# Layer 0's last sixteen modulation chunks inside its attention core, one pair of banks for scores, mask ahead of normalising

## The chip, the core and the metric

The kernel runs on one NeuronCore of a Trainium2 chip. A core has TensorE (PE in the profile: matmuls, with its weight loads shown as PEld), VectorE (DVE), ScalarE (ACT), GpSimd (POOL) and SyncE (SP, which here issues all DMAs). They run side by side, each through its own queue in order, and wait for each other by semaphores. Matmul results land in PSUM, eight banks of 512 fp32 columns. The metric is the time of one execution on the device in microseconds (us), the median of several runs.

## What is computed

One step of a four-layer trunk over 512 latent and 128 context tokens of 1024 channels, all in float32. Layers 0 and 3 mix tokens by windowed attention with a sink logit, layer 1 by pooling, layer 2 by a Fourier transform; every layer ends in a gated convolutional FFN. Each layer takes six modulation vectors from the conditioning through a 1024 x 6144 matrix:

```python
def ada_mods(cond, w, b):
    cond = cond.reshape(-1, D_MODEL)
    mod = (jax.nn.silu(cond) @ w + b)[:, None, :]
    return jnp.split(mod, 6, axis=-1)

def attend_block(qb, keys, values, masks, sink):
    ...
        s = jnp.einsum('bqkgd,bskd->bkgqs', qb, kp).astype(jnp.float32) * scale
        if mk is not None:
            s = jnp.where(mk, s, NEG_INF)
    ...
        m = jnp.maximum(m, jnp.max(s, axis=-1))
    denom = jnp.exp(sink_f - m)
    ...
        p = jnp.exp(s - m[..., None])
        denom = denom + jnp.sum(p, axis=-1)
        out = out + jnp.einsum('bkgqs,bskd->bqkgd', p.astype(vp.dtype), vp).astype(jnp.float32)
    out = out / jnp.moveaxis(denom, -1, 1)[..., None]

def trunk(...):
    ...
        sh1, sc1, g1, sh2, sc2, g2 = ada_mods(cond, ada_w[i], ada_b[i])
        h = modulate(rmsnorm(x, norm_mix[i]), sh1, sc1)
    ...
        x = x + g1 * mix
        h = modulate(rmsnorm(x, norm_ffn[i]), sh2, sc2)
        x = x + g2 * conv_ffn(h, ffn_w_in[i], ffn_conv_w[i], ffn_conv_b[i], ffn_w_out[i])
```

A query block of 128 tokens sees its own block, one block on each side and the 128 cached keys; the context block sees only itself.

## The kernel before

**Units.** All large products run as units: 128 output channels over all 644 token columns, each fp32 product made from three products of split operands (high x high, low x high, high x low), twice 322 columns wide (`unit`, matmuls at L457; the first two units of a norm are interleaved by `unit_pair`, L480). ScalarE makes the high part of the next weights (L803), VectorE the low part (L1057). Units alternate between banks 0-1 and 2-3. An attention layer has 12 units for Q, K and V, then its attention core, then 8 units for W_o.

**Modulation chunks.** A layer's modulation matrix is cut into 24 chunks of 256 columns, 1 MB each, in two buffers `ada_w`. For each chunk PE multiplies it with the conditioning into bank 6 (`ada_multiply`, L541), VectorE copies the row out (`ada_copy`, L1068), PE turns it into columns in bank 7 (`ada_turn`, L552), and VectorE adds the bias (`ada_add`, L1075). Layers 1 to 3 get theirs during the FFN of the layer before. Layer 0 makes chunks 0 to 7 at the start, chunks 8 to 19 behind its twelve QKV units and chunks 20 to 23 behind the first four W_o units. The first norm needs only chunks 0 to 7.

**The attention core.** Forty items w: five token blocks (0 to 3 latent, 4 the context) times eight tiles of two heads. Blocks 1 and 2 have 512 keys, blocks 0 and 3 have 384 real ones (block 3 is masked over the full 512), the context block 128. The steps of an item are: scores by PE (L620 over the tokens, L623 over the cache); mask and maximum by VectorE, per head (L1265, then L1270); exponential and its sum by ScalarE (L923, L925); normalising by VectorE (L1279, L1280, one scale per head, L1282); transposes of the probabilities by PE into banks 4 and 5 (L635); copy out by ScalarE (L935); product with the values by PE (L649) into bank 6 or 7; the split into high (ScalarE, L941) and low (VectorE, L1289). Scores of item w lie in banks 0-1 or 2-3 by its parity. The order is written out by hand, and each engine goes through it in order:

```python
for w in range(w0, w0 + 42):        # PE
    scores(w); values(w - 2); turn(w - 1)
for w in range(w0, w0 + 42):        # ScalarE
    exps(w); out_hi(w - 2); turned(w - 1)
for w in range(w0, w0 + 43):        # VectorE
    normed(w - 1); masked(w); out_lo(w - 3)
```

(the bounds at both ends are left out here). `scores(w)` waits until both heads' maxima of item w-2 are made, `masked(w)` for its scores and for the transposes of item w-2, `normed(w-1)` for both exponentials, `turn(w-1)` for each head's scale.

**SP's queue.** SP issues the loads in the order in which they are written: in layer 0 a weight unit and a chunk in turn, each when its buffer is free; then the two cache outputs; then the FFN's loads.

## Time and profile before

| | |
|---|---|
| median of 3 runs | 2988.97 us (2988.23 to 2990.68) |
| span of the profiled execution | 2988.2 us |
| PE busy | 2801.6 us (94%), 19936 matmul instructions |
| PE weight loads busy | 2645.5 us (89%) |
| DVE busy | 1607.8 us (54%) |
| ACT busy | 1184.5 us (40%) |
| POOL busy | 109.7 us (4%) |
| DMA queue q1 | 277.93 MB, 27.0% of 16 engines |
| chain that ended last | PE 86%; DVE 6%; ACT 6%; issue 2%; DMA 1% |

The profiled execution's span lies 0.8 us under the median of the runs. Busy time is a share of the whole span and mixes stages: the two attention cores (about 187 to 343 us and 2287 to 2443 us) look unlike the rest. What sets the time of a stage is read from its own chain and waits.

### The profile page before, as it was taken

The numbers are of one execution on the slowest core, as the hardware profiler recorded it, in microseconds if no ns is written. First come the engines' busy times: TensorE is split into PE (matmuls) and PEld (weight loads), VectorE is DVE, ScalarE is ACT, GpSimd is POOL, SyncE is SP. The second block draws the span as 40 slices with busy tenths as digits, with TensorE's granted clock in tenths as the row PEclk, the third lists the DMA queues.
The fourth block names the chain that finished last, engine by engine and source line by source line (L and its number), as shares of the span: only waits on it lengthen the run. The fifth ranks groups of instructions, "written<-read, shape, count | busy, mean of one in ns | idle before, by whom it ended". The sixth has DMA issues, their size and how long they took to land.

```text
span 2988.2 us, 51513 instructions
## 1 busy us (share of the span) xinstructions
PE 2801.6 (94%) x19936; PEld 2645.5 (89%) x19936; DVE 1607.8 (54%) x2878; ACT 1184.5 (40%) x2042; POOL 109.7 (4%) x71
## 2 busy tenths in 40 slices
PE   5977799999998999999989999999998779999999
PEld 4965699999998999999969999999997569999999
DVE  2667556625644664366342665366367754663662
ACT  2347445414423552243232543244234754541441
POOL 1000010000002000000201000000100001000000
PEclk7989899999999999999989999999998989999999
DMA  6410133323320332333201332333121002221222
GB/s 233 181 64 1 50 125 134 137 74 135 136 93 33 138 134 103 123 133 130 66 24 57 120 134 100 111 134 127 63 78 36 1 15 61 78 84 64 73 85 74
DMA packets 62431, 279.67 MB, mean 94 GB/s; under 512 B 7392, under 2 KB 9568, under 8 KB 49632
## 3 DMA queue, kind: packets, MB, share of 16 engines
q1 hardware_dynamic: 62304, 277.93, 27.0%
q8 instruction: 86, 1.41, 0.2%
q14 instruction: 41, 0.34, 0.0%
HBM read 274.74 MB, written 3.16 MB: 93 GB/s over the span
## 4 chain that ended last, share of the span: by engine, by line
PE 86%; DVE 6%; ACT 6%; issue 2%; DMA 1%; SPq 0%; POOL 0%; DVEq 0%; ACTq 0%
PE ps L457 73%; ACT prob L923 3%; PE ps L541 3%; PE ps L480 3%; PE ps L743 1%; PE ps L552 1%; DVE prob L1265 1%; DVE prob L1282 1%; PE ps L502 1%; DMA ada_w<-in_ada_w 1%; ACT stat L925 1%; PE ps L680 1%; PE ps L649 1%; PE ps L510 1%; PE ps L635 1%
## 5 line engine op out<-in xcount | busy, mean ns | idle before, releaser
L457 PE MATMUL ps<-h_hi,w_hi 128*128 128x322 f32 x3392 | 799.8, 317 | 7.2 <-DVE w_lo L1057 4.1
L457 PE MATMUL ps<-h_lo,w_hi 128*128 128x322 f32 x3392 | 784.8, 313 | 0.0
L457 PE MATMUL ps<-h_hi,w_lo 128*128 128x322 f32 x3392 | 780.6, 312 | 0.0
L803 ACT ACTIVATE w_hi<-w_raw 128x1024 fp32r<-128x1024 f32 (+1 forms) x288 | 325.5, 1130 | 1037.1 <-PE ps L457 921.1
L457 PEld LDWEIGHTS ps<-h_hi,w_hi 128*128 128x128 f32 x3392 | 569.6, 190 | 34.0 <-issue 28.4
L457 PEld LDWEIGHTS ps<-h_lo,w_hi 128*128 128x128 f32 x3392 | 577.4, 190 | 0.0
L457 PEld LDWEIGHTS ps<-h_hi,w_lo 128*128 128x128 f32 x3392 | 577.0, 190 | 0.0
L1057 DVE TENSOR_TENSOR w_lo<-w_raw,w_hi 128x1024 fp32r<-128x1024 f32 (+1 forms) x288 | 377.3, 1310 | 67.6 <-ACT w_hi L803 65.9
L1177 DVE SCALAR_TENSOR_TENSOR x<-ps,mods,x 128x321 f32<-128x321 f32 (+5 forms) x264 | 99.9, 435 | 537.1 <-PE ps L457 537.1
L457 PE MATMUL ps<-f_hi,w_hi 128*128 128x322 f32 x1408 | 325.1, 312 | 0.0
L457 PE MATMUL ps<-f_hi,w_lo 128*128 128x322 f32 x1408 | 324.5, 312 | 0.0
L457 PE MATMUL ps<-f_lo,w_hi 128*128 128x322 f32 x1408 | 323.2, 311 | 0.0
L1357 DVE SCALAR_TENSOR_TENSOR conv_out<-u_pad,conv,conv_out 128x644 f32<-128x644 f32 x176 | 156.6, 890 | 208.7 <-ACT conv_out L1003 208.7
L457 PEld LDWEIGHTS ps<-f_hi,w_hi 128*128 128x128 f32 x1408 | 237.9, 190 | 2.5 <-issue 2.5
L457 PEld LDWEIGHTS ps<-f_hi,w_lo 128*128 128x128 f32 x1408 | 238.4, 190 | 0.0
L457 PEld LDWEIGHTS ps<-f_lo,w_hi 128*128 128x128 f32 x1408 | 237.9, 190 | 0.0
L998 ACT ACTIVATE u_pad<-scaled 128x512 f32<-128x512 f32 x352 | 178.4, 555 | 132.1 <-DVE scaled L1164 132.0
L1164 DVE TENSOR_TENSOR scaled<-ps,rstd 128x644 f32<-128x644 f32 x200 | 164.6, 823 | 96.2 <-PE ps L457 91.6
L438 POOL TENSOR_TENSOR sq_sum<-sq_sum,sq 128x644 f32<-128x644 f32 x56 | 107.3, 1916 | 2397.3 <-ACT sq L825 2301.9
L1003 ACT ACTIVATE conv_out<-u_pad,conv 128x644 f32<-128x644 f32 x176 | 163.0, 926 | 39.8 <-ACT u_pad L998 39.3
L1359 DVE SCALAR_TENSOR_TENSOR conv_out<-u_pad,conv,conv_out 128x644 f32<-128x644 f32 x176 | 156.6, 890 | 24.0 <-DVE conv_out L1357 5.5
L923 ACT ACTIVATE prob<-prob,stat 128x512 f32<-128x512 f32 (+2 forms) x160 | 100.6, 629 | 99.0 <-DVE stat L1270 99.0
(119 smaller groups left out, 2533.1 us busy)
## 6 DMA issues: line engine op xcount, KB each, us to landing
ada_w<-in_ada_w SPq DMA_DIRECT2D x96, 1024.0 KB, 5.5
w_raw<-in_w_in SPq DMA_DIRECT2D x176, 512.0 KB, 3.6
w_raw<-in_w_out SPq DMA_DIRECT2D x64, 704.0 KB, 4.0
w_raw<-in_w_qkv SPq DMA_DIRECT2D x24, 512.0 KB, 5.1
w_raw<-in_w_o SPq DMA_DIRECT2D x16, 512.0 KB, 3.8
w_raw<-in_w_fnet SPq DMA_DIRECT2D x8, 512.0 KB, 3.6
x<-in_x SPq DMA_DIRECT2D x1, 2576.0 KB, 15.5
out_y<-x SPq DMA_DIRECT2D x8, 322.0 KB, 3.7
```

The lines of the kernel that those rows point to most:

```text
L438: pool.tensor_tensor(sq_sum[:], sq_sum[:], sq[kk % 2][:], ALU.add).then_inc(sq_added, 1)
L457: mm = pe.matmul(ps[:, 2 * par + hf, 0:NH], w[par][:, kk, :], b[:, hf * NH:(hf + 1) * NH], start=(kk == 0 and n == 0), stop=(kk == k - 1 a ...
L480: mm = pe.matmul(ps[:, 2 * s + hf, 0:NH], w[s][:, kk, :], b[:, kk, hf * NH:(hf + 1) * NH], start=(kk == 0 and n == 0), stop=(kk == KT - 1 ...
L803: act.activation(w_hi[par][:, 0:k, :], w_raw[par][:, 0:k, :], ACT.Copy).then_inc(hi_made, 1)
L923: act.activation(prob[w % 2][hd][:, lo:hi], prob[w % 2][hd][:, lo:hi], ACT.Exp, bias=st[:, 1:2], scale=HD ** -0.5, accum_out=st[:, 2:3])
L998: op = act.activation(u_pad[par][:, at + 1:at + 1 + n], scaled[par][:, at:at + n], ACT.Identity, bias=scaled[par][:, SH0 + cnd:SH0 + cnd + 1])
L1003: act.activation(conv_out[par][:], u_pad[par][:, 1:NT + 1], ACT.Identity, bias=conv[:, v, 3:4] if isint else conv[:, bass.ds(v, 1), 3], sc ...
L1057: dve.tensor_tensor(w_lo[par][:, 0:k, :], w_raw[par][:, 0:k, :], w_hi[par][:, 0:k, :].bitcast(F32), ALU.subtract).then_inc(lo_made, 1)
L1164: dve.tensor_tensor(halves(scaled[par][:]), product(par), halves(rstd[:]), ALU.mult).then_inc(taken[par], 1)
L1177: op = dve.scalar_tensor_tensor(xt, ps[:, 2 * par + bank, col:col + n], gt, xt, ALU.mult, ALU.add)
L1357: own.link(dve.scalar_tensor_tensor(conv_out[par][:], u_pad[par][:, 0:NT], cw(0), conv_out[par][:], ALU.mult, ALU.add))
L1359: dve.scalar_tensor_tensor(conv_out[par][:], u_pad[par][:, 2:NT + 2], cw(2), conv_out[par][:], ALU.mult, ALU.add).then_inc(conv_done, 1)
```

## The change

Layer 0's chunks 8 to 23 are no longer made behind units. They are made inside layer 0's attention core, one at the end of each odd item: chunk 8 + (w-1)/2 on items 1, 3, ... 31 (counted from the core's first), each with the turn of the chunk before; VectorE copies and adds one item later. Banks 6 and 7 are then needed by chunks during the core, so the value products move to banks 2 and 3, and scores of all items lie in banks 0 and 1; `scores(w)` now waits for the maxima of item w-1. On VectorE `masked(w)` stands ahead of `normed(w-1)`. SP loads chunks 8 and 9 with units 2 and 3, and chunks 10 to 23 behind the cache outputs, which themselves are now issued behind unit 13 and ahead of unit 14. Bank use and VectorE's order change in layer 3's core as well. No arithmetic changes, nor the number of instructions.

```diff
@@ sync
                 for n in range(MIX_UNITS[kind]):
                     if n >= 2:
                         load_units(u0 + n, 1)
-                    if layer == 0 and FIRST_CHUNKS + n < NCH:
-                        load_chunk(FIRST_CHUNKS + n, n % 2, chunk_rows(FIRST_CHUNKS + n))
-                if kind == "attn":
-
-                    sp.wait_ge(qk_ready, 10 * (a + 1))
...
+                    if layer == 0 and n in (2, 3):
+                        load_chunk(FIRST_CHUNKS + n - 2, n % 2, chunk_rows(FIRST_CHUNKS + n - 2))
+                    if kind == "attn" and n == 13:
+                        sp.wait_ge(qk_ready, 10 * (a + 1))
+                        sp.wait_ge(qkv_out, 12 * (a + 1))
...
+                        if layer == 0:
+                            for c in range(FIRST_CHUNKS + 2, NCH):
+                                load_chunk(c, c % 2, chunk_rows(c))
@@ tensor
-                    first_layers_chunk(0)
-                    for n in range(1, 12):
...
-                        first_layers_chunk(n)
...
-                    if layer == 0:
-                        ada_turn(FIRST_CHUNKS + 11)
-                        pe.wait_ge(ada_done, FIRST_CHUNKS + 12)
                     sum_heads(layer, 9)
...
-                        if w - w0 >= 2:
-                            pe.wait_ge(max_made, 2 * (w - 1))
+                        if w - w0 >= 1:
+                            pe.wait_ge(max_made, 2 * w)
...
-                            out = ps[:, 2 * (w % 2) + hd, :]
+                            out = ps[:, hd, :]
...
-                                mm = pe.matmul(ps[HD * hd:HD * hd + HD, 6 + w % 2, 0:P], v,
+                                mm = pe.matmul(ps[HD * hd:HD * hd + HD, 2 + w % 2, 0:P], v,
...
                         if 1 <= w - w0 <= 40:
                             turn(w - 1)
+                        c = chunk_of_work(layer, w)
+                        if c is not None:
+                            ada_multiply(c, c % 2, c // 2)
+                            if c > FIRST_CHUNKS:
+                                ada_turn(c - 1)
+                    if layer == 0:
+                        ada_turn(NCH - 1)
                     pe.wait_ge(ol_made, 40 * (a + 1))
                     for n in range(12, 20):
                         unit(u0 + n, n % 2, KT, h_tiles, None, (u0 + n) // 2)
-                        if layer == 0 and FIRST_CHUNKS + n < NCH:
-                            ada_multiply(FIRST_CHUNKS + n, n % 2, (FIRST_CHUNKS + n) // 2)
-                        if layer == 0 and 12 < n <= NCH - FIRST_CHUNKS:
-                            ada_turn(FIRST_CHUNKS + n - 1)
@@ vector
                     for w in range(w0, w0 + 43):
+                        if w < w0 + 40:
+                            masked(w)
                         if 1 <= w - w0 <= 40:
                             normed(w - 1)
-                        if w < w0 + 40:
-                            masked(w)
                         if w - w0 >= 3:
                             out_lo(w - 3)
+                        c = chunk_of_work(layer, w - 1)
+                        if c is not None:
+                            ada_copy(c)
+                            if c > FIRST_CHUNKS:
+                                ada_add(c - 1, 0, CT * (c - 1))
```

In the instruction order below, line numbers are those of each kernel: L635, L620, L623 and L649 of before are L628, L613, L616 and L642 of the change, and L1265, L1270, L1279, L1280, L1282, L1289 are L1255, L1260, L1269, L1270, L1272, L1279.

PE in layer 0's core, an item of 512 keys before: the end of one item's transposes (L635), then the scores of the next (L620, L623), then its value products (L649).

```order
596 L635 MATMUL ps<-ident,prob01 128x128 [waits pt_made,p_ready]
597 L635 MATMUL ps<-ident,prob01 128x128 x3
598 L620 MATMUL ps<-qkv 128x384 [waits qk_ready,max_made]
599 L623 MATMUL ps<-ck,qkv 128x128
600 L620 MATMUL ps<-qkv 128x384
601 L623 MATMUL ps<-ck,qkv 128x128
602 L649 MATMUL ps<-probT00,v_tok 64x128 [waits pt_made,ol_made]
```

PE at such a place in the changed kernel, after an odd item.

```order
602 L628 MATMUL ps<-ident,prob01 128x128 [waits pt_made,p_ready]
603 L628 MATMUL ps<-ident,prob01 128x128 x3
604 L548 MATMUL ps<-ada_w0,cond_act 32x256 [waits ada_row,ada_in0]
605 L548 MATMUL ps<-ada_w0,cond_act 32x256 x7
606 L559 MATMUL ps<-pick,ada_rows 128x2 [waits ada_done,ada_row]
607 L559 MATMUL ps<-pick,ada_rows 128x2
608 L613 MATMUL ps<-qkv 128x384 [waits qk_ready,max_made]
609 L616 MATMUL ps<-ck,qkv 128x128
610 L613 MATMUL ps<-qkv 128x384
611 L616 MATMUL ps<-ck,qkv 128x128
612 L642 MATMUL ps<-probT00,v_tok 64x128 [waits pt_made,ol_made]
```

The multiply of a chunk and the turn of the one before stand between the transposes and the next scores; the order of scores, values and transposes is unchanged.

VectorE in layer 0's core before: the low half of an older item (L1289), normalising (prob10, prob11), then the mask of the next item (prob00, prob01).

```order
275 L1289 TENSOR_TENSOR h_lo<-ps,h_hi 128x128 [waits oh_made]
276 L1279 TENSOR_TENSOR stat<-stat 128x2 [waits exp_made]
277 L1280 RECIPROCAL stat<-stat 128x2 [waits dve_own]
278 L1282 TENSOR_SCALAR prob10<-prob10,stat 128x512 [waits dve_own]
279 L1282 TENSOR_SCALAR prob11<-prob11,stat 128x512
280 L1265 ISA prob00,stat<-ps,band 128x512 [waits s_done,t_done]
281 L1265 ISA stat 128x1
282 L1270 TENSOR_SCALAR stat<-stat,neg_sink 128x1 [waits dve_own]
283 L1265 ISA prob01,stat<-ps,band 128x512 [waits s_done]
284 L1265 ISA stat 128x1
285 L1270 TENSOR_SCALAR stat<-stat,neg_sink 128x1 [waits dve_own]
```

VectorE at such a place in the changed kernel, on an even item of layer 0 (the first head's mask stands just above).

```order
262 L1255 ISA prob01,stat<-ps,band 128x512 [waits s_done]
263 L1255 ISA stat 128x1
264 L1260 TENSOR_SCALAR stat<-stat,neg_sink 128x1 [waits dve_own]
265 L1269 TENSOR_TENSOR stat<-stat 128x2 [waits exp_made]
266 L1270 RECIPROCAL stat<-stat 128x2 [waits dve_own]
267 L1272 TENSOR_SCALAR prob10<-prob10,stat 128x512 [waits dve_own]
268 L1272 TENSOR_SCALAR prob11<-prob11,stat 128x512
269 L1279 TENSOR_TENSOR h_lo<-ps,h_hi 128x128 [waits oh_made]
270 L1064 COPY ada_rows<-ps 128x256 [waits ada_col,ada_mm]
271 L1071 TENSOR_TENSOR mods0<-ps,ada_bias 128x4 [waits ada_col]
272 L1255 ISA prob10,stat<-ps,band 128x512 [waits s_done,t_done]
```

The mask of an item now stands ahead of the normalising of the item before, and the chunk's copy and add stand behind both.

## Rows read from the trace of the kernel before

**Rows 1.** Chain that ended last, 236 to 250 us: shares of the chain by line

```profile
by line: ACT prob L923 34.6%; DVE prob L1265 17.1%; DVE prob L1282 14.7%; issue 14.0%; DVE stat L1270 6.4%; ACT stat L925 5.5%; DVE stat L1280 5.1%; DVE stat L1279 3.7%; DVE stat L1265 0.5%
```

**Rows 2.** Waits, 187 to 343 us: who for whom, total us, times, longest us

```profile
DVE prob L1265 <- PE ps L623: 0.7, 1, 0.7
```

**Rows 3.** Timeline, VectorE, one item: start us, length us, instruction [idle before]

```profile
236.86 0.68 DVE L1265 CUSTOM_DVE_ANT_0 prob<-ps,band 128x512 f32<-128x512 f32 x1
...
238.44 0.21 DVE L1270 TENSOR_SCALAR stat<-stat,neg_sink 128x1 f32<-128x1 f32 x1
238.57 0.28 DVE L1289 TENSOR_TENSOR h_lo<-ps,h_hi 128x128 fp32r<-128x128 f32 x1
239.76 0.17 DVE L1279 TENSOR_TENSOR stat<-stat 128x2 f32<-128x2 f32 x1 [0.91 <-ACT stat L925]
...
240.16 0.88 DVE L1282 TENSOR_SCALAR prob<-prob,stat 128x512 f32<-128x512 f32 x2
240.96 0.69 DVE L1265 CUSTOM_DVE_ANT_0 prob<-ps,band 128x512 f32<-128x512 f32 x1
```

**Rows 4.** Timeline, TensorE, the same stretch: eight transposes, then scores over 512 keys

```profile
233.82 0.86 PEld L635 LDWEIGHTS ps<-ident,prob 128*128 128x128 f32 x8 [0.17 <-issue]
...
234.84 0.31 PEld L620 LDWEIGHTS ps<-qkv 64*128 64x128 f32 x4 [0.17 <-issue]
234.84 0.92 PE L620 MATMUL ps<-qkv 64*128 64x384 f32 x4
...
235.60 0.39 PE L623 MATMUL ps<-ck,qkv 64*128 64x128 f32 x4
```

**Rows 5.** Timeline, items of other widths: blocks 0, 3 and the context

```profile
216.19 0.75 DVE L1282 TENSOR_SCALAR prob<-prob,stat 128x384 f32<-128x384 f32 x2
...
216.85 0.55 DVE L1265 CUSTOM_DVE_ANT_0 prob<-ps,band 128x384 f32<-128x384 f32 x1
...
220.47 0.68 DVE L1265 CUSTOM_DVE_ANT_0 prob<-ps,band 128x512 f32<-128x512 f32 x1
...
312.26 0.71 PE L620 MATMUL ps<-qkv 64*128 64x256 f32 x4
...
324.12 0.28 DVE L1265 CUSTOM_DVE_ANT_0 prob<-ps,band 128x128 f32<-128x128 f32 x1
...
326.38 0.48 DVE L1282 TENSOR_SCALAR prob<-prob,stat 128x128 f32<-128x128 f32 x2
...
326.78 0.28 DVE L1265 CUSTOM_DVE_ANT_0 prob<-ps,band 128x128 f32<-128x128 f32 x1
```

**Rows 6.** Timeline, an early item at the lower clock: scores and the mask after them

```profile
200.58 1.23 PE L620 MATMUL ps<-qkv 64*128 64x256 f32 x4
...
202.37 0.56 DVE L1265 CUSTOM_DVE_ANT_0 prob<-ps,band 128x384 f32<-128x384 f32 x1 [0.75 <-PE ps L623]
```

**Rows 7.** Timeline, the head sums once a QKV unit, layer 0 and layer 3

```profile
158.22 1.17 PE L502 MATMUL ps<-two_heads,sq 128*128 128x2 f32 x10
...
168.59 1.17 PE L502 MATMUL ps<-two_heads,sq 128*128 128x2 f32 x10
...
2254.57 1.17 PE L502 MATMUL ps<-two_heads,sq 128*128 128x2 f32 x10
...
2263.36 1.17 PE L502 MATMUL ps<-two_heads,sq 128*128 128x2 f32 x10
```

**Rows 8.** Timeline, behind the last QKV unit, layer 0 and layer 3

```profile
173.36 1.07 PE L541 MATMUL ps<-ada_w,cond_act 128*32 128x256 f32 x16
...
180.17 2.29 PE L502 MATMUL ps<-two_heads,sq 128*128 128x2 f32 x10 [3.26 <-DVE mods L1075]
...
2280.41 1.73 PE L502 MATMUL ps<-two_heads,sq 128*128 128x2 f32 x10 [2.87 <-DVE qkv L1221]
```

**Rows 9.** Windows: length, busy of PE, PEld, DVE, ACT, POOL, clock, DMA share, GB/s

```profile
300.00:320.00 20.00, 11.78 (x124) 9.32 (x124) 14.78 (x57) 14.98 (x49) 0.00 (x0) 1.00 0.01 2
320.00:330.00 10.00, 5.84 (x52) 3.68 (x51) 6.83 (x42) 6.96 (x34) 0.00 (x0) 0.93 0.00 0
```

More of the change, by code:

```diff
@@ L310, in build, with chunk_of_work @@
         WORK = [(nb, tile) for nb in range(5) for tile in range(KT)]
+        def chunk_of_work(layer, w):
+            c = FIRST_CHUNKS + (w - 1) // 2
+            return c if layer == 0 and w % 2 and FIRST_CHUNKS <= c < NCH else None
         block = ctx.enter_context(nc.Block())
```

36 lines of the change are left out of this document (10 added, 26 removed).

## The prediction

> **What bounds the kernel now.** I read the waits of layer 0's attention core first, then its chain, then one item in order of time, and last the matmul stages beside it. Almost all of the span is TensorE multiplying units of weights; only the two attention cores (some 156 us each, 40 items each) are bound by something else, and the change works there. In the core's chain of waits ScalarE's exponential (L923) and VectorE's mask (L1265) and normalising scale (L1282) alternate, and no PE line is among the costly ones [rows 1]. The reader should see why in the rows of one item: VectorE sits idle for 0.91 us until the exponentials are done, normalises item w-1, and only then masks item w, after which ScalarE starts again; mask to mask is 240.96 - 236.86 = 4.10 us [rows 3]. PE's scores are ready long before: in the whole core VectorE waited for scores once, 0.7 us [rows 2]. Outside the cores, PE is the bound, and layer 0's chunks lie openly on it: QKV units come every 168.59 - 158.22 = 10.37 us in layer 0 and every 2263.36 - 2254.57 = 8.79 us in layer 3, which has no chunks [rows 7].
>
> **What the removals give.** One chunk (sixteen multiplies and the turn of the one before) costs 10.37 - 8.79 = 1.58 us of PE. Chunks 10 to 18 stand between QKV units and are on the path: 9 x 1.58 = 14.2. Chunks 8 and 9 stand before unit 2, where PE waits for VectorE's w_lo anyway, so I give them nothing. Behind unit 11 layer 0 goes from 173.36 (chunk 19) to 180.17 (the sums of the last tile), held by the chunk's chain of copy, turn and add, which is 6.8 us; in layer 3 the same place is the 0.5 us of transposes left and the idle 2.87 us, about 3.4: another 3.4 saved [rows 8]. Four chunks between W_o units: 4 x 1.58 = 6.3. Together 14.2 + 3.4 + 6.3 = 23.9 us saved. The DMAs move too: the loads of chunks 10 to 23 now stand behind the two cache writes on SP's queue and ahead of units 14 to 19. Each chunk has two buffers and comes due every second item, so a load has four items, over 16 us, while chunks were fed every 10.37 us before beside a weight unit; and the last is issued when chunk 21 is done (item 27), thirteen items before unit 14 is wanted. I price SP at nothing; if that cover went, each late load would cost a few us.
>
> **What the core pays.** TensorE's program order per item stays: scores(w), values(w-2), transposes(w-1), and now on every odd item a chunk. VectorE's is now mask(w), normalise(w-1). So mask(w+1) needs scores(w+1), these stand on PE behind the transposes of w-1, and those need the normalising of w-1, which stands on VectorE behind mask(w). That is one closed loop per item. Before it was open: scores(w), for the mask behind the normalising of w-1, were issued ahead of those transposes. A second pair of banks would not open it; the order does it. The scores' new wait, for both maxima of the item before, is met early, since the transposes behind which they stand come later.
>
> One turn of the loop, with 512 keys (384 of tokens, 128 cached): mask start to the second head's last scalar operation 238.44 - 236.86 = 1.58, and 0.13 until the next instruction can start; normalising 239.76 to 241.04 = 1.28; together 2.99 of VectorE [rows 3]. Then the second head's four transposes, half of 0.86 = 0.43, and 0.16 until the scores start (234.84 - 234.68); scores of 1.15 from 234.84 to 235.99 [rows 4]. For the two handovers I take 0.15, an estimate: VectorE to PE 0.05, PE to VectorE 0.1, ends 0.05 and 0.3. Sum 2.99 + 0.59 + 1.15 + 0.15 = 4.88 against 4.10: **+0.78** for each of 16 items. Both heads' scores count in full, because their weight loads go out together (four in 0.31 us [rows 4]); if head 0 were done 0.3 earlier, the loop would be 0.3 shorter, the low end.
>
> Eight items of block 3 multiply over 256 token keys instead of 384: scores shorter by 0.92 - 0.71 = 0.21, one transpose less per head 0.11 [rows 4, 5]: 4.56, **+0.46**. Eight items of block 0 are like them, and mask 384: two masks at 0.55 for 0.68, two scales at 0.75 together for 0.88, so 0.39 less again, 4.17 against 220.47 - 216.85 = 3.62 [rows 5]: **+0.55**. The eight context items mask 128 keys: masks 0.28 and scales 0.48 make VectorE's part 2.99 - 0.80 - 0.40 = 1.79; one transpose, the gap and short scores some 0.9 more: 2.7 at full clock against 2.66 now [rows 5], and about 3.2 where the clock is at its lower level; I take **+0.3**, ends 0 and 0.6. Sum: 12.5 + 3.7 + 4.4 + 2.4 = 23.0 us. The core's first three items run at the lower clock: scores to mask took 1.79 us there (200.58 to 202.37) [rows 6] against 1.04 as reckoned above, and the transposes also double; this is on the loop now, about +2, ends 0 and 5. So a core without chunks grows by **25 us** (layer 3).
>
> In layer 0 each chunk stands between the transposes and the next scores, inside the loop: 16 x 1.58 = 25.3, and about 1.5 more for the two at the lower clock, together 27; layer 0's core grows by **52 us**. VectorE's copy (and its add) for a chunk is covered: it is queued behind the normalising, where VectorE now waits 4.88 - 2.99 = 1.9 us for PE. ScalarE is not near the loop, since each exponential is done over 3 us before its normalising. Moving the value banks costs nothing.
>
> Net: 25 + 52 - 23.9 = **+53 us** on a profiled execution of 2988.2, which is 0.8 under the median, hence 3042 us.
>
> One rule bears on this. The row of the scores' weight loads starts at 234.84 with the scores themselves, 0.16 behind the transposes' last weight load: over an unmet wait nothing was pulled ahead [rows 4]. The Trainium skill (TensorE: Matmul & The Clock Gate, Step-by-step: what each phase is for) says that PE can pull weight loads ahead of running matmuls while matmuls stay in program order. By it the 0.16 could vanish here and the sum would be 80 x 0.16 = 13 us less; by the row nothing of it vanishes.
>
> **Rivals.** (a) *Open loop, faster.* If scores(w+1) could run ahead of the transposes, or PE's part were under 4.10 - 2.99 = 1.11 us, items would stay at 4.10 or fall, and chunks would ride in PE's idle time: 2989 - 23.9 = 2965, or less. The point from which it decides is that 1.11; the rows give 1.89. 6 in 100.
> (b) *Half hidden.* Heads finish apart, handovers are short, and part of a chunk is covered: loop 4.5 instead of 4.88 (64 x 0.35 = 22 less) and chunks at 1.1 (8 less): 3012. 13 in 100.
> (c) *The clock falls.* In 300 to 320 PE was 0.59 busy and kept 1.00; in 320 to 330 it was 0.58 busy, with weight loads at 3.68 of 10 instead of 9.32 of 20, and the mean granted clock was 0.93, falling to the lower level, 1.2 GHz [rows 9]. With items stretched, block 3 of layer 3 has 11.78 / 20 x 4.10 / 4.56 = 0.53. If the clock falls in blocks 1 to 3 there, scores and transposes on the loop take about 1.3 us more: 24 x 1.3 = 31 us, 3073. The Trainium skill (same page, What's actually happening) has the low rate as the default, which activity releases; it leans to this case, and the row at 0.59 against it. 13 in 100.
> (d) *The change does little:* +53 and -24 cancel through a loop near 4.2 us: within 0.2%, 3 in 100.
>
> **How the numbers follow.** My forecast, the closed loop with chunks in it, 3020 to 3065, has 65 in 100 and the time 3042. The range needs 8 in 10: it takes in the forecast's bounds (handovers 80 x 0.15 = 12 either way, context and start 8), the nearer half of (b) and of (c): 3014 to 3072. About 0.2% is what a measurement of this kernel can tell from no change. Faster by more 0.06, within 0.03, slower 0.91.
>
> **What would show it.** Right: in the core, mask to mask 4.9 us in blocks 1 and 2 of layer 3, and 4.9 and 6.5 in turn in layer 0; VectorE idle before L1255 until PE's scores, in nearly all of 80 items, some 1.6 us each; ScalarE idle more; QKV units at 8.8 us in layer 0. Wrong: VectorE idle before the normalising until ScalarE, as now; a core of layer 3 no longer than 156 us; or SP's loads as what the chunks wait for. If layer 3's core grows by much more than 25 us, look at the granted clock there.

## The result, and the profile after

The changed kernel takes 3059.81 us (median of four runs, 3057.82 to 3066.29) against 2989.16 us for the kernel before on the same chip: a ratio of 1.0238, with a 95% interval of 1.0223 to 1.0252. It is slower by 70.6 us. The forecast was slower by 53 us, and 3059.81 lies within its range of 3014 to 3072.

The page of the changed kernel's profiled execution begins with the span, then the busy time, share of the span and instruction count of each engine, the granted clock in 40 slices, and the shares of the chain that ended last:

```profile
span 3058.0 us, 51514 instructions
...
PE 2835.4 (93%) x19936; PEld 2665.6 (87%) x19936; DVE 1606.1 (53%) x2878; ACT 1195.1 (39%) x2042; POOL 109.6 (4%) x71
...
PEclk9989799999999999999999999999998879999999
```

The number of multiplies is what it was, and the span is longer by 3058.0 - 2988.2 = 69.8 us. The digits of the clock at slices 3 to 5 and 31 to 33 are where the two attention cores stand. To see where the 69.8 us are, I cut both spans at the same places, namely at the first scores of a core, and where the chain that ended last enters and leaves the W_o units behind it:

| stretch | before | after | difference | forecast |
|---|---|---|---|---|
| start to layer 0's core | 187.0 | 168.9 | -18.1 | -17.6 |
| layer 0's core | 156.0 | 219.0 | +63.0 | +52 |
| layer 0's W_o units | 66.7 | 59.4 | -7.3 | -6.3 |
| layer 3's core | 155.6 | 189.1 | +33.5 | +25 |
| layer 3's W_o units | 59.9 | 58.8 | -1.1 | 0 |

Before rounding the sum is +69.9. What lies outside these five stretches moved a little and cancels: 2.0 us longer between layer 0's W_o units and layer 3's core (1.5 of it ahead of layer 1's first units, where the mean granted clock is 0.87 instead of 0.90), and 2.0 us shorter behind layer 3's W_o units (clock 0.93 instead of 0.86). What the change took out came back as forecast. What it put in cost more than forecast, in both cores by about the same amount, 8.5 and 11 us.

The first place to look is who waits for whom in layer 3's core, which has no chunks, so that only the order is new there. These are waits of the changed kernel from 2326 to 2515 us (engine and line waiting, engine and line waited for: total us, times, longest us):

```profile
PEld ps L628 <- DVE prob L1272: 68.3, 39, 2.6
...
DVE prob L1255 <- PE ps L616: 58.7, 31, 3.6
DVE prob L1255 <- PE ps L613: 9.2, 8, 1.9
...
PEld ps L613 <- issue: 7.2, 36, 0.3
```

Before, VectorE's mask waited for scores once in a core [rows 2]. Now it waits in 31 + 8 = 39 of 40 items, 67.9 us in all, and TensorE's transposes (L628) wait in 39 of 40 items for the normalising scale (L1272). Two engines that wait for each other in all items but one, each for an instruction that the other issues behind its own wait, are what a closed loop looks like in this view.

One item at full clock shows the loop turning once (changed kernel, timeline of layer 3's core, a few of its rows; start, length, instruction, and in brackets the idle time before it and its releaser):

```profile
2392.31 0.69 DVE L1255 CUSTOM_DVE_ANT_0 prob<-ps,band 128x512 f32<-128x512 f32 x1 [1.76 <-PE ps L616]
...
2394.42 0.88 DVE L1272 TENSOR_SCALAR prob<-prob,stat 128x512 f32<-128x512 f32 x2
...
2394.96 0.86 PEld L628 LDWEIGHTS ps<-ident,prob 128*128 128x128 f32 x8 [2.00 <-DVE prob L1272]
...
2395.98 0.92 PE L613 MATMUL ps<-qkv 64*128 64x384 f32 x4
...
2396.74 0.39 PE L616 MATMUL ps<-ck,qkv 64*128 64x128 f32 x4
...
2397.26 0.69 DVE L1255 CUSTOM_DVE_ANT_0 prob<-ps,band 128x512 f32<-128x512 f32 x1 [1.76 <-PE ps L616]
```

Mask to mask it is 2397.26 - 2392.31 = 4.95 us, where it was 4.10 [rows 3]. The 0.91 us in which VectorE had waited for the exponentials [rows 3] are gone, as the change's order must make them, and 1.76 us of waiting for scores stand in their place.

The chain that ended last, from 2392 to 2412 us, by line, says the same of who sets the pace:

```profile
by line: DVE prob L1255 25.8%; PE ps L628 21.9%; PE ps L613 18.2%; DVE prob L1272 9.9%; DVE stat L1260 8.5%; PE ps L616 6.6%; issue 4.3%; DVE stat L1270 3.6%; DVE stat L1269 1.6%; DVE stat L1255 0.8%
```

ScalarE, the first name in this view before [rows 1], is not in it. TensorE, which was not in it, has 21.9 + 18.2 + 6.6 = 46.7%.

In layer 0 a chunk stands in every second turn (changed kernel, timeline of layer 0's core):

```profile
255.18 0.69 DVE L1255 CUSTOM_DVE_ANT_0 prob<-ps,band 128x512 f32<-128x512 f32 x1 [1.36 <-PE ps L616]
...
258.86 1.07 PE L548 MATMUL ps<-ada_w,cond_act 128*32 128x256 f32 x16
...
260.39 0.92 PE L613 MATMUL ps<-qkv 64*128 64x384 f32 x4
...
261.67 0.69 DVE L1255 CUSTOM_DVE_ANT_0 prob<-ps,band 128x512 f32<-128x512 f32 x1 [3.30 <-PE ps L616]
...
266.62 0.69 DVE L1255 CUSTOM_DVE_ANT_0 prob<-ps,band 128x512 f32<-128x512 f32 x1 [1.36 <-PE ps L616]
```

The item with the chunk takes 261.67 - 255.18 = 6.49 us and the next 266.62 - 261.67 = 4.95. The chunk's multiplies and its turn stand from 258.86 until the scores' start at 260.39, between the transposes and the scores that VectorE waits for, and cost 6.49 - 4.95 = 1.54 us each time.

### The profile page after: what moved, and what is told of

The parts are those of the page before. It is cut to its first block, busy times and chain, and to the rows that moved or that the text cites. A ratio compares the mean times of both kernels' runs of the same rounds, so it can differ in the third digit from the quotient of the medians.

```text
span 3058.0 us, 51514 instructions
## 1 busy us (share of the span) xinstructions
PE 2835.4 (93%) x19936; PEld 2665.6 (87%) x19936; DVE 1606.1 (53%) x2878; ACT 1195.1 (39%) x2042; POOL 109.6 (4%) x71
## 4 chain that ended last, share of the span: by engine, by line
PE 88%; DVE 8%; issue 1%; ACT 1%; DMA 1%; SPq 0%; POOL 0%; DVEq 0%; ACTq 0%
PE ps L464 71%; PE ps L548 3%; DVE prob L1255 3%; PE ps L487 3%; PE ps L628 3%; PE ps L613 2%; PE ps L739 1%; PE ps L559 1%; DVE prob L1272 1%; DVE stat L1260 1%; PE ps L509 1%; DMA ada_w<-in_ada_w 1%; PE ps L616 1%; PE ps L676 1%; PE ps L517 1%
## 5 line engine op out<-in xcount | busy, mean ns | idle before, releaser
L1053 DVE TENSOR_TENSOR w_lo<-w_raw,w_hi 128x1024 fp32r<-128x1024 f32 (+1 forms) x288 | 377.1, 1309 | 59.9 <-ACT w_hi L799 58.2
L1349 DVE SCALAR_TENSOR_TENSOR conv_out<-u_pad,conv,conv_out 128x644 f32<-128x644 f32 x176 | 156.5, 889 | 208.7 <-ACT conv_out L999 208.7
L628 PE MATMUL ps<-ident,prob 128*128 128x128 f32 x480 | 80.4, 309 | 115.5 <-DVE prob L1272 115.5
L628 PEld LDWEIGHTS ps<-ident,prob 128*128 128x128 f32 x480 | 57.1, 151 | 140.5 <-DVE prob L1272 138.2
```

The source lines that it names most:

```text
L628: mm = pe.transpose(ps[:, 4 + hd, b * P:(b + 1) * P], prob[w % 2][hd][:, b * P:(b + 1) * P], ident[:])
L1053: dve.tensor_tensor(w_lo[par][:, 0:k, :], w_raw[par][:, 0:k, :], w_hi[par][:, 0:k, :].bitcast(F32), ALU.subtract).then_inc(lo_made, 1)
L1349: own.link(dve.scalar_tensor_tensor(conv_out[par][:], u_pad[par][:, 0:NT], cw(0), conv_out[par][:], ALU.mult, ALU.add))
```

## The experiments

The theory: a core is set by a loop through the program orders of VectorE and TensorE, and the chunk is dear because it stands in that loop. Its rivals: the shared pair of score banks is what holds the scores back; the chunk costs its PE time wherever it stands; the lengthening is the granted clock's doing. All ratios are against the kernel before on the same chip. Line numbers differ from kernel to kernel by a few lines. What a row is can be told from its names: `prob<-ps,band` is the mask.

### The old VectorE order in the changed kernel

```diff
                     for w in range(w0, w0 + 43):
-                        if w < w0 + 40:
-                            masked(w)
                         if 1 <= w - w0 <= 40:
                             normed(w - 1)
+                        if w < w0 + 40:
+                            masked(w)
```

> The changed kernel with VectorE's order of before (normalise w-1, then mask w); chunks in the core and one pair of score banks stay. Theory (the loop is closed by the order of VectorE and PE, not by the banks): scores of an item are again issued ahead of the transposes on which the normalising waits, so layer 3's core is back at 4.10 us per item and 156 us; in layer 0 PE has 0.87 us between the end of scores (235.99) and the next mask (236.86), so a chunk of 1.58 lengthens each of 16 odd items by 0.7: core 168; the 25.5 us saved beside the core stay: about 2989 - 25.5 + 12 = 2975 us. Rival (the single bank pair makes scores wait and holds the loop): layer 3 stays at 4.9 us per item and the time at 3050 to 3060.

Measured: 2973.42 us, ratio 0.9942 (0.9925 to 0.9958), span 2972.5. Layer 3's core takes 155.3 us, layer 0's 166.7 with its sixteen chunks. The timeline of VectorE in layer 3's core has the wait for the exponentials again and the period of 4.09:

```profile
2321.53 0.16 DVE L1269 TENSOR_TENSOR stat<-stat 128x2 f32<-128x2 f32 x1 [0.91 <-ACT stat L921]
...
2322.73 0.68 DVE L1255 CUSTOM_DVE_ANT_0 prob<-ps,band 128x512 f32<-128x512 f32 x1
...
2326.82 0.68 DVE L1255 CUSTOM_DVE_ANT_0 prob<-ps,band 128x512 f32<-128x512 f32 x1
```

This one edit takes back 3058.0 - 2972.5 = 85.5 us. The moved chunks and the shared banks without the new order make the kernel faster than before. A chunk in the core then costs (166.7 - 156.0) / 16 = 0.67 us on the mean, and 0.80 in blocks 1 and 2 (items of 4.90 and 4.10 us in turn), instead of 1.54. In the old order the scores are done 0.87 us ahead of their mask [rows 3, 4], and the chunk uses that up before it costs anything: the mask behind a chunk now waits for scores. Here is one in this kernel's timeline of layer 0's core:

```profile
238.02 0.69 DVE L1255 CUSTOM_DVE_ANT_0 prob<-ps,band 128x512 f32<-128x512 f32 x1 [0.72 <-PE ps L616]
```

### The new VectorE order alone, in the kernel before

```diff
                     for w in range(w0, w0 + 43):
-                        if 1 <= w - w0 <= 40:
-                            normed(w - 1)
                         if w < w0 + 40:
                             masked(w)
+                        if 1 <= w - w0 <= 40:
+                            normed(w - 1)
```

> The kernel before with one edit: mask of item w ahead of normalising w-1 on VectorE. Two pairs of score banks, chunks behind units. Theory: this alone closes the loop: items of 4.2, 4.95, 4.6 and 2.7 us in blocks 0, 1 and 2, 3 and context, clock drops as in the changed kernel, so both cores near 189 us instead of 156: about 2989 + 66 = 3055 us. Rival (banks): with two pairs the scores run ahead and the items stay at 4.10 or fall to 3.5: 2945 to 2990.

Measured: 3053.31 us, ratio 1.0206 (1.0189 to 1.0223), span 3051.2. This kernel has two pairs of score banks, and its cores have no chunks, and still they take 189.8 and 187.8 us, as layer 3's core of the changed kernel does. Its timeline, in layer 0's core:

```profile
240.38 0.69 DVE L1265 CUSTOM_DVE_ANT_0 prob<-ps,band 128x512 f32<-128x512 f32 x1 [1.76 <-PE ps L623]
...
245.33 0.69 DVE L1265 CUSTOM_DVE_ANT_0 prob<-ps,band 128x512 f32<-128x512 f32 x1 [1.76 <-PE ps L623]
```

The period is 4.95 and the wait 1.76, to the hundredth what the changed kernel has with one pair of banks. So the second pair doesn't open the loop, as the prediction had it.

### One pair of score banks alone, in the kernel before

```diff
-                        if w - w0 >= 2:
-                            pe.wait_ge(max_made, 2 * (w - 1))
+                        if w - w0 >= 1:
+                            pe.wait_ge(max_made, 2 * w)
...
-                            out = ps[:, 2 * (w % 2) + hd, :]
+                            out = ps[:, hd, :]
...
-                                mm = pe.matmul(ps[HD * hd:HD * hd + HD, 6 + w % 2, 0:P], v,
+                                mm = pe.matmul(ps[HD * hd:HD * hd + HD, 2 + w % 2, 0:P], v,
...
-                                out=prob[w % 2][hd][:, lo:hi], in0=ps[:, 2 * (w % 2) + hd, lo:hi],
+                                out=prob[w % 2][hd][:, lo:hi], in0=ps[:, hd, lo:hi],
```

> The kernel before with one pair of score banks and the value products in banks 2 and 3, nothing else moved. Theory: scores wait for the maxima of the item before, which are made before the transposes ahead of them are issued, so nothing changes: 2989 us, within 3. Rival (banks bind): the items lengthen by the scores, some 1 us each, 3050 to 3070.

Measured: 2988.97 us, ratio 0.9996 (0.9986 to 1.0005), span 2988.2, the very span of the kernel before. The period of its masks in layer 3's core is 4.10, as in [rows 3]:

```profile
2334.35 0.68 DVE L1265 CUSTOM_DVE_ANT_0 prob<-ps,band 128x512 f32<-128x512 f32 x1
...
2338.45 0.68 DVE L1265 CUSTOM_DVE_ANT_0 prob<-ps,band 128x512 f32<-128x512 f32 x1
```

In the old order the second pair of score banks bought nothing, and giving it up costs nothing. That leaves the order and the chunks.

### Idle TensorE filled, to see what the clock adds

The changed kernel's layer 3 core grew by 33.5 us, but its items at full clock account for less. I read their periods in the trace: 4.95 us for the sixteen items of blocks 1 and 2, 4.59 for the eight of block 3, 4.19 for the eight of block 0, and 2.74 for the context's. Against 4.10, 4.10, 3.62 and 2.66 [rows 3, 5], this is 16 x 0.85 + 8 x 0.49 + 8 x 0.57 + 8 x 0.08 = 22.7 us. The other 10.8 are in items whose mean granted clock is below 1.00. Nine of blocks 0 to 3 take 5.2 to 6.8 us and hold 8.5 us over their periods at full clock. Of the context's, four take 3.21 us at a clock of 0.50 to 0.69, which is 1.9 us more. In the kernel before, the context's items take 2.65 us at 0.50 and at 1.00 alike, for TensorE was not on their loop. One of the slow stretches in the changed kernel's timeline of layer 3's core:

```profile
2369.96 0.69 DVE L1255 CUSTOM_DVE_ANT_0 prob<-ps,band 128x512 f32<-128x512 f32 x1 [2.17 <-PE ps L616]
...
2374.51 1.66 PE L613 MATMUL ps<-qkv 64*128 64x384 f32 x4
...
2376.73 0.69 DVE L1255 CUSTOM_DVE_ANT_0 prob<-ps,band 128x512 f32<-128x512 f32 x1 [3.58 <-PE ps L616]
```

The four multiplies of L613 take 1.66 us here and 0.92 in the item above, and this item takes 6.77 us. To test the clock by itself, eight multiplies that nobody reads were put into each item of layer 3's core, ahead of the transposes, where TensorE waits for VectorE. They only add work:

```diff
                             values(w - 2)
+                        if layer and 1 <= w - w0 <= 40:
+                            for j in range(8):
+                                pe.matmul(ps[32 * (j % 4):32 * (j % 4) + 32, ADA_ROWS, 0:AW], cond_act[:, j % 4, :],
+                                          ada_w[1][:, j % 4, :], start=True, stop=True, skip_group_check=True)
                         if 1 <= w - w0 <= 40:
                             turn(w - 1)
```

> The changed kernel plus eight small matmuls per item of layer 3's core, in the time in which PE waits for the normalising (between value products and transposes); their result is used by nobody. It tells the clock's share from the loop's. Theory: 10 us of the 33 by which layer 3's core grew are TensorE at its lower level in stretches of 2350 to 2510; with PE busier the granted clock stays at 1.00 and the core falls from 188.7 to 179 to 184 in spite of more work: 3050 to 3055 us. Rival (the clock does not follow from PE's idle time, or the longer items have another cause): same clock, core 189 or longer by up to 0.5 us per item: 3060 to 3080.

Measured: 3046.33 us, ratio 1.0184 (1.0167 to 1.0201), span 3043.2. Layer 3's core takes 178.9 us, 10.2 less than without the filler. 155.6 + 22.7 = 178.3 is what the items at full clock come to. The windows of that core (length, busy of PE, PEld, DVE, ACT and POOL, the granted clock as a share of 2.4 GHz, DMA share, GB/s), first of the changed kernel:

```profile
2327.00:2366.00 39.00, 23.28 (x198) 17.52 (x198) 24.23 (x92) 20.88 (x69) 0.00 (x0) 0.82 0.11 35
2366.00:2406.00 40.00, 28.59 (x228) 21.23 (x229) 23.04 (x85) 24.01 (x71) 0.00 (x0) 0.83 0.00 0
```

and then with the filler:

```profile
2323.00:2362.00 39.00, 30.75 (x326) 20.18 (x326) 25.12 (x97) 21.32 (x71) 0.00 (x0) 0.86 0.11 35
2362.00:2402.00 40.00, 33.10 (x378) 22.21 (x378) 24.88 (x92) 25.56 (x75) 0.00 (x0) 1.00 0.01 2
```

Without the filler the granted clock falls again and again to its lower level, 1.2 GHz, so that the means are 0.82 and 0.83, while with it the second window has 2.4 GHz throughout. So about 10 of the 33.5 us are the clock's.

One limit: the profiled span fell by 3058.0 - 3043.2 = 14.8 us, and only 10.2 lie in layer 3's core. Layer 0's core, in which nothing was changed, is 3.4 us shorter here (215.6 against 219.0). What the clock takes in such a core thus differs by a few us between two profiled executions, and a difference of that size in one core is not a reading.

### The chunk ahead of the transposes

The chunk stands where TensorE waits for the normalising, instead of behind the transposes, where VectorE waits for TensorE:

```diff
                             values(w - 2)
-                        if 1 <= w - w0 <= 40:
-                            turn(w - 1)
                         c = chunk_of_work(layer, w)
                         if c is not None:
                             ada_multiply(c, c % 2, c // 2)
                             if c > FIRST_CHUNKS:
                                 ada_turn(c - 1)
+                        if 1 <= w - w0 <= 40:
+                            turn(w - 1)
```

> The changed kernel with each chunk ahead of the item's transposes instead of behind them, VectorE's order and all else kept. Theory (a chunk behind the transposes stands inside the closed loop; ahead of them it lies in the time in which PE waits for the normalising, about 1.5 us per item): layer 0's core falls from 219 to about 192 us, its items at 4.95 with and without a chunk, layer 3's core stays near 189: 3060 - 27 = 3033 us, some more off if the busier PE keeps its clock. Rival (chunks cost PE time wherever they stand): 3055 to 3060.

Measured: 3029.29 us, ratio 1.0129 (1.0113 to 1.0144), span 3031.7. Layer 0's core takes 189.5 us with its sixteen chunks, as much as without any in the kernel with only the new VectorE order (189.8). The timeline of layer 0's core:

```profile
257.08 0.69 DVE L1255 CUSTOM_DVE_ANT_0 prob<-ps,band 128x512 f32<-128x512 f32 x1 [1.76 <-PE ps L616]
...
262.03 0.69 DVE L1255 CUSTOM_DVE_ANT_0 prob<-ps,band 128x512 f32<-128x512 f32 x1 [1.36 <-PE ps L616]
...
262.85 1.07 PE L548 MATMUL ps<-ada_w,cond_act 128*32 128x256 f32 x16
...
264.68 1.09 PE L628 MATMUL ps<-ident,prob 128*128 128x128 f32 x8 [0.22 <-DVE prob L1272]
...
266.98 0.69 DVE L1255 CUSTOM_DVE_ANT_0 prob<-ps,band 128x512 f32<-128x512 f32 x1 [1.76 <-PE ps L616]
```

The item without a chunk takes 262.03 - 257.08 = 4.95 us and the one with it 266.98 - 262.03 = 4.95. The transposes find the normalised rows after another 0.22 us, where TensorE otherwise waited some 2 us. The same sixteen multiplies and their turn, a few instructions earlier on the same engine, cost 0 instead of 1.54 us. So it is the order that costs, and not the amount of TensorE's work.

### The old order, the chunk right behind the scores

In the changed kernel with the old VectorE order, the chunk goes ahead of the values (the edit on VectorE is the one shown above):

```diff
                             scores(w)
+                        c = chunk_of_work(layer, w)
+                        if c is not None:
+                            ada_multiply(c, c % 2, c // 2)
+                            if c > FIRST_CHUNKS:
+                                ada_turn(c - 1)
                         if w - w0 >= 2:
                             values(w - 2)
                         if 1 <= w - w0 <= 40:
                             turn(w - 1)
-                        c = chunk_of_work(layer, w)
-                        if c is not None:
-                            ada_multiply(c, c % 2, c // 2)
-                            if c > FIRST_CHUNKS:
-                                ada_turn(c - 1)
```

> The order_back kernel (VectorE normalises first) with each chunk between an item's scores and value products instead of behind the transposes. Theory: with the loop open PE's idle time lies ahead of the value products (0.9 us) and the transposes have 0.8 us until ScalarE reads them, so the 1.58 us of a chunk fit: layer 0's core falls from 166.7 to 156 to 159 us, layer 3's stays at 155: 2973 - 9 = 2964 us. Rival (VectorE's copy and add, about 0.9 us per chunk in an idle time of 0.9, or the late transposes hold ScalarE): 2970 to 2975.

Measured: 2963.92 us, ratio 0.9914 (0.99 to 0.9928), span 2962.1. Layer 0's core takes 156.4 us, so the chunks that cost 0.67 us each behind the transposes now cost (156.4 - 156.0) / 16 = 0.03. Timeline of layer 0's core:

```profile
239.65 0.68 DVE L1255 CUSTOM_DVE_ANT_0 prob<-ps,band 128x512 f32<-128x512 f32 x1
...
241.73 0.92 PE L613 MATMUL ps<-qkv 64*128 64x384 f32 x4
...
242.81 1.07 PE L548 MATMUL ps<-ada_w,cond_act 128*32 128x256 f32 x16
243.75 0.68 DVE L1255 CUSTOM_DVE_ANT_0 prob<-ps,band 128x512 f32<-128x512 f32 x1
...
247.84 0.68 DVE L1255 CUSTOM_DVE_ANT_0 prob<-ps,band 128x512 f32<-128x512 f32 x1
```

The mask comes every 4.10 and 4.09 us with a chunk in every second item. This is the move of the chunks with all of its gain and none of its price, 2988.2 - 2962.1 = 26.1 us less span than before. The core is what it was. The gain lies ahead of it (it starts at 165.2 instead of 187.0; in the kernels of this study with the chunks moved, at 165.2 to 168.9) and behind it.

### The new order with the scores one item ahead

If VectorE is to mask item w ahead of normalising w-1 at no cost, the scores of w+1 have to stand on TensorE ahead of the transposes of w-1. This edit of the changed kernel puts them there. ScalarE's order follows TensorE's, with its copies of the transposed rows ahead of the copy of the older item's values; no run leaves ScalarE's order as it was, so what that part is worth is not shown. Item w+1's masked scores then need a place while w-1 is still being transposed, so there is a third pair of buffers, laid over two tables that the core doesn't read (they are loaded anew for each attention layer):

```diff
+            prob.append([rope_cos, rope_sin])
...
-                                                  prob[w % 2][hd][:, b * P:(b + 1) * P], ident[:])
+                                                  prob[(w - w0) % 3][hd][:, b * P:(b + 1) * P], ident[:])
...
+                    scores(w0)
                     for w in range(w0, w0 + 42):
-                        if w < w0 + 40:
-                            scores(w)
-                        if w - w0 >= 2:
-                            values(w - 2)
+                        if w + 1 < w0 + 40:
+                            scores(w + 1)
                         if 1 <= w - w0 <= 40:
                             turn(w - 1)
+                        if w - w0 >= 2:
+                            values(w - 2)
...
                             exps(w)
-                        if w - w0 >= 2:
-                            out_hi(w - 2)
                         if 1 <= w - w0 <= 40:
                             turned(w - 1)
+                        if w - w0 >= 2:
+                            out_hi(w - 2)
...
-                        if w - w0 >= 2:
-                            dve.wait_ge(t_done, 2 * (w - 1))
+                        if w - w0 >= 3:
+                            dve.wait_ge(t_done, 2 * (w - 2))
```

> The changed kernel with PE's order opened: scores of item w+1 are issued ahead of the transposes of w-1, value products behind them; ScalarE copies the transposes before the value products' high part; a third pair of probability tiles (in the two rotary tables, unused by then) so that the mask need not wait for the transposes of w-1. Mask ahead of normalising and one bank pair stay. Theory: the loop is mask 1.8, scores 1.15, handovers, some 3.2 us, and each engine has 3.2 to 3.3 us of work per item: items of 3.4 us, layer 3's core about 130 us; in layer 0 PE has 4.0 on average with chunks, core about 150: 2989 - 25.5 - 25 - 6 = 2932 us. Rival (another wait closes the loop, through ScalarE or the two transpose banks): items of 4 us and over, 2960 to 2990.

Measured: 2915.2 us, ratio 0.9748 (0.9735 to 0.9762), span 2911.3. Layer 3's core takes 121.3 us instead of 155.6, layer 0's 142.5 with its chunks. It is the fastest of the kernels here, 144.6 us under the changed one. Its timeline of layer 3's core (the third pair has the name of the table that it lies on):

```profile
2290.08 0.69 DVE L1257 CUSTOM_DVE_ANT_0 prob<-ps,band 128x512 f32<-128x512 f32 x1
...
2291.94 0.92 PE L614 MATMUL ps<-qkv 64*128 64x384 f32 x4
...
2293.01 1.09 PE L629 MATMUL ps<-ident,prob 128*128 128x128 f32 x8
...
2293.21 0.69 DVE L1257 CUSTOM_DVE_ANT_0 rope_cos<-ps,band 128x512 f32<-128x512 f32 x1
...
2296.35 0.69 DVE L1257 CUSTOM_DVE_ANT_0 prob<-ps,band 128x512 f32<-128x512 f32 x1
```

The scores run at 2291.94, ahead of the transposes at 2293.01, and the masks come every 3.13 and 3.14 us, with no idle time before them. The windows, one of layer 3's core and one of layer 0's with chunks, tell which engine sets the time:

```profile
2260.00:2300.00 40.00, 38.34 (x385) 29.26 (x382) 37.96 (x146) 38.19 (x123) 0.00 (x0) 1.00 0.01 2
```

```profile
190.00:230.00 40.00, 39.51 (x428) 29.00 (x428) 34.35 (x131) 32.00 (x99) 0.00 (x0) 1.00 0.40 138
```

In layer 3's core PE, VectorE and ScalarE are each busy for 38 of 40 us. In layer 0's PE is busy for 39.51 of 40, and the chunks are on the path again, at (142.5 - 121.3) / 16 = 1.3 us each, since nothing is left for them to lie beside.

I had expected 2932 us, with 3.4 us an item, since I took 3.2 to 3.3 us of work an item for each engine. It was less: 38 of 40 us busy at 3.13 us an item is 3.0 us. The mechanism was right and the item shorter.

### Which of its parts does it

Two kernels take one part of this away. The first has VectorE's old order again, with all else as above:

```diff
-                        if w < w0 + 40:
-                            masked(w)
                         if 1 <= w - w0 <= 40:
                             normed(w - 1)
+                        if w < w0 + 40:
+                            masked(w)
```

> The scores_first kernel with VectorE's order of before (normalise w-1, then mask w). It tells whether moving the mask ahead is worth anything once PE's order is open. Theory: mask w again stands behind the exponentials of w-1, and the loop exponential 1.9, normalise 1.3, mask 0.9 keeps items at 4.10: layer 3's core back at 155 us, layer 0's at 156 to 160, time 2960 to 2970. Rival (PE's order and the third pair do it alone): as scores_first, 2915 to 2925.

Measured: 2969.02 us, ratio 0.9929 (0.9913 to 0.9946), span 2968.9, layer 3's core 158.2 us. VectorE in that core:

```profile
2305.53 0.16 DVE L1271 TENSOR_TENSOR stat<-stat 128x2 f32<-128x2 f32 x1 [0.91 <-ACT stat L923]
...
2306.73 0.68 DVE L1257 CUSTOM_DVE_ANT_0 prob<-ps,band 128x512 f32<-128x512 f32 x1
...
2310.82 0.68 DVE L1257 CUSTOM_DVE_ANT_0 prob<-ps,band 128x512 f32<-128x512 f32 x1
```

The period is 4.09 again (some items take 4.27), and the 0.91 us in which VectorE waits for the exponentials are back. Scores one item ahead are worth nothing while VectorE normalises first: then the loop is VectorE, ScalarE's exponentials, VectorE, as in the kernel before [rows 1, 3].

The second keeps the new orders and gives up the third pair of buffers:

```diff
-            prob.append([rope_cos, rope_sin])
...
-                                                  prob[(w - w0) % 3][hd][:, b * P:(b + 1) * P], ident[:])
+                                                  prob[w % 2][hd][:, b * P:(b + 1) * P], ident[:])
...
-                        if w - w0 >= 3:
-                            dve.wait_ge(t_done, 2 * (w - 2))
+                        if w - w0 >= 2:
+                            dve.wait_ge(t_done, 2 * (w - 1))
```

> The scores_first kernel with two pairs of probability tiles as before, so the mask of item w+1 waits for the transposes of w-1. It tells whether the third pair is needed. Theory: a loop of mask 1.7, normalise 1.3, second head's transposes 0.6, handovers 0.2, some 3.8 to 4.0 us per item against 3.13 with three pairs: layer 3's core near 143, layer 0's (chunks behind the value products, outside this loop) near 152: 2915 + 22 + 8 = 2945 us. Rival (the pair is not what binds): 2915 to 2920.

Measured: 2956.05 us, ratio 0.9893 (0.9877 to 0.991), span 2954.0, layer 3's core 148.2 us:

```profile
2303.40 0.69 DVE L1256 CUSTOM_DVE_ANT_0 prob<-ps,band 128x512 f32<-128x512 f32 x1 [0.87 <-PE ps L628]
...
2307.47 0.69 DVE L1256 CUSTOM_DVE_ANT_0 prob<-ps,band 128x512 f32<-128x512 f32 x1 [0.87 <-PE ps L628]
```

The mask now waits 0.87 us for the transposes that free its buffer, and the period is 4.07. I had expected 2945, with cores of 143 and 152 us for the 148.2 and 156.9 measured, so I had priced this wait too low. The order opens one loop and the buffer another, and only both together give 3.13.

## Why the prediction was right, point by point

**The removals.** I forecast 17.6 us ahead of the core and 6.3 behind it, and measured 18.1 and 7.3. The QKV units of layer 0 now come as often as in layer 3 without chunks [rows 7] (changed kernel, head sums of three units following each other):

```profile
144.92 1.17 PE L509 MATMUL ps<-two_heads,sq 128*128 128x2 f32 x10
...
153.72 1.17 PE L509 MATMUL ps<-two_heads,sq 128*128 128x2 f32 x10
...
161.98 1.25 PE L509 MATMUL ps<-two_heads,sq 128*128 128x2 f32 x10 [2.87 <-DVE qkv L1217]
```

153.72 - 144.92 = 8.80 us, and behind the last unit stands the idle time of 2.87 us that layer 3 has in [rows 8]. The chunks' loads, priced at nothing, cost nothing: in layer 0's core no engine waits for a DMA, while SP waits for PE to free a chunk's buffer (waits of SP's queue in the changed kernel, 168 to 388 us):

```profile
SPq L337 <- PE ps L548: 153.2, 14, 12.6
```

**The closed loop, item by item.** Every piece lies within 0.08 us of its term:

| piece, 512 keys | forecast | measured |
|---|---|---|
| VectorE, mask to end of normalising | 2.99 | 2392.31 to 2395.30 = 2.99 |
| half the transposes, the gap, VectorE to PE | 0.43 + 0.16 + 0.05 = 0.64 | 2395.30 to 2395.98 = 0.68 |
| scores of both heads | 1.15 | 2395.98 to 2397.13 = 1.15 |
| PE to VectorE | 0.10 | 2397.13 to 2397.26 = 0.13 |
| period, blocks 1 and 2 | 4.88 | 4.95 |
| period, block 3 | 4.56 | 4.59 |
| period, block 0 | 4.17 | 4.19 |
| period, context | 2.7 | 2.74 |

The two handovers, which I had called an estimate, were low by 0.07 us together, worth 16 x 0.07 + 8 x 0.03 + 8 x 0.02 = 1.5 us a core. For the context I had taken +0.3, between 2.7 at full clock and 3.2 at the lower level. At full clock it is +0.08, 1.8 us a core less, and the items at the lower level, at 3.21 as reckoned, count with the clock here. So the loop's forecast of 23.0 us stands against 22.7 at full clock.

**The chunks in the loop.** Forecast 16 x 1.58 + 1.5 = 27 us; measured 16 x 1.54 = 24.6, and layer 0's core of the changed kernel is 219.0 - 189.8 = 29.2 us longer than with the new order alone. Of the difference of 4.6, 0.9 is the turn of the last chunk, which I had not on the path: it stands alone between the last values and the first W_o unit. The other 3.7 is the clock's, which takes 14.8 us here, as worked out below, and 189.8 - 156.0 - 22.7 = 11.1 there. How much of it comes of items with a chunk being longer at the lower level (8.71 us where 6.49 is the item at full clock), and how much is chance, is not shown.

**The term that was mis-sized: the clock.** I gave it 2 us at the start of each core and 1.5 for two chunks, and made the rest a rival of its own, all of blocks 1 to 3 of layer 3 at the lower level or none, +31 us at 13 in 100, and left layer 0 out of it. It was neither. The clock fell for one or a few items at a time, in both cores, and stayed down through most of the context's. In layer 3 it took 33.5 - 22.7 = 10.8 us, of which the filler gave back 10.2. In layer 0 the items at full clock, the chunks and the last turn come to 156.0 + 22.7 + 24.6 + 0.9 = 204.2 us, and the core took 219.0, so the clock took 14.8. That fits the items: nine of blocks 0 to 3, each with a mean granted clock below 1.00, hold 12.2 us over what such items take at full clock, and six of the context's, at 0.50, take 3.21 us, 2.8 more. Layer 0's share was read in this way, and not taken away by an experiment. With 10.8 and 14.8 in place of 2 and 3.5 the sum is 3062, and the stretches beside the cores, 2.6 us shorter than forecast, bring it to 3059.5, against 3059.8 measured.

The step of the forecast that failed was to decide the clock by one mean busy share against one row of before. That row, at 0.59 busy, kept 1.00 [rows 9], and the changed kernel's window from 2366 to 2406, at 28.59 / 40 = 0.71 busy, got 0.83. (A low clock makes PE busy for longer, so the share is partly its own result; at full clock this stretch would be lower.) What I had in hand was that the other window of before, with the same share, had 0.93 [rows 9]. A partial fall should have been the forecast's middle, and not a case outside it. That the time still fell within the range is in part luck: the range reached up to 3072 by half of a case that was about layer 3 alone, and more than half of what the clock took was in layer 0.

The rule from the Trainium skill (TensorE: Matmul & The Clock Gate, Step-by-step: what each phase is for) by which PE can pull weight loads ahead of running matmuls would have made the item 0.16 us shorter. In the changed kernel's waits the weight loads are idle ahead of the scores' (PEld, L613) for 7.2 us in 36 items, 0.20 each: the gap stayed. I had put it down to an unmet wait, and that was wrong. Of the maxima for which the scores at 2395.98 wait, the last was made at 2394.11 (end of L1260 in the same timeline), and in the kernel before they wait for an item further back. What keeps the gap is open.

**The rivals.** (a), the open loop, needed the scores ahead of the transposes, and that is what the kernel with the scores one item ahead does, with 3.13 us an item and a third pair of buffers. Nothing in the changed kernel's own code did it. (b), half hidden, is out: both heads' scores count in full, 1.15, and so does the chunk, 1.54. (c) came in part, as said; its price of 1.3 us an item was right (5.91 us at a clock of 0.50 against 4.59 in block 3 of layer 0). (d) is out: the two sides did not cancel.

## What to carry to other kernels

Draw a software pipeline as the loop through all engines' program orders before moving a step on one of them. A step that is moved ahead on one engine needs the step that feeds it moved ahead of the matching wait on the engine that makes it, and often one more buffer: the swap on VectorE alone cost 2.1%, and with TensorE's and ScalarE's orders and a third pair of buffers, and the chunks moved, it gained 2.5%. Work meant to fill an engine's idle time belongs right ahead of the instruction that waits there, and not between that instruction and the next result that somebody else waits for: by its place alone the same chunk cost 1.54 or 0 us with the new VectorE order, and 0.67 or 0.03 with the old. Where TensorE has no idle time left, as in layer 0's core of the fastest kernel here, it costs 1.3.

## What the hardware did that I had not expected

**Added work made the kernel faster.** The filler's 20576 - 19936 = 640 multiplies (by the page's count), whose results nobody reads, took 10.2 us off the core that they were put into, for from 2362 us on the clock stayed at 2.4 GHz, where it had fallen to 1.2 GHz at times. The kernel's time went from 3059.81 to 3046.33 us, and the intervals of the two ratios do not meet.

**The lower clock cost nothing where TensorE was off the loop.** The context's items of the kernel before take 2.65 us at a granted clock of 0.50 as at 1.00; those of the changed kernel take 3.21 and 2.74.

**Busy share alone does not tell where the clock falls.** Two windows of before at 0.59 and 0.58 had 1.00 and 0.93 [rows 9], one of the changed kernel at 0.71 had 0.83, and one with the filler at 33.10 / 40 = 0.83 had 1.00. What in a core's pattern decides it stays open: between the first two and the third the order of waits and bursts differs, and no run here changed that alone at an equal share.
